# Regrouping when gathered expert rows are consumed in a five-tile streaming encoder step, and moving two small stages and a PSUM tile with it

## The chip, the cores and the metric

The kernel runs on one core of one Trainium2 chip. The metric is device time in microseconds (us) of one launch. Engines are named as in the profile: PE (matmuls), PEld (its weight loads), DVE, ACT, POOL (which issues the gathers) and SP (which issues the plain transfers).

## The reference, cut to what matters

One layer over 528 prompt rows (16 meta rows and 512) and 64 sample rows: a mixer (forgetting attention and a chunked recurrence), an output projection, and a product-key retrieval of single-neuron experts.

```python
q = (xb @ w_query).reshape(T, PEER_HEADS, 2, PEER_HALF)
s = jnp.einsum('thcd,hcnd->thcn', q, sub_keys)
sa, ia = lax.top_k(s[:, :, 0], PEER_TOPK)
sb, ib = lax.top_k(s[:, :, 1], PEER_TOPK)
...
top_s, top_j = lax.top_k(cand, PEER_TOPK)
eidx = jnp.take_along_axis(cidx, top_j, axis=-1)
gate = jax.nn.softmax(top_s.astype(jnp.float32), axis=-1).astype(xb.dtype)
act = jax.nn.gelu(jnp.einsum('thkd,td->thk', expert_u[eidx], xb), approximate=False)
return jnp.einsum('thk,thkd->td', gate * act, expert_v[eidx])
```

Each token chooses 8 x 16 = 128 experts. Each needs one row of `expert_u` (1024 floats) for a dot product with the token and one row of `expert_v` to be added up with a weight.

## The kernel before, in words

**Tiles.** Tile 0 holds the 64 sample rows and the 16 meta rows; tiles 1 to 4 hold 128 prompt rows each. For each tile in turn: attention in eight heads, the recurrence ("levels", "masks", four gram products), a norm, the output projection, a second norm, the query projection in two halves, the key scores, and the top-k on DVE that chooses the experts.

**Gathers.** The experts of tile t-1 are fetched and used while tile t is computed; those of tile 4 come after all tiles. One gather of POOL brings one row for each of 128 partitions, 512 KB. There are 576 gathers of u rows and 576 of v rows. They share a ring of 17 slots (`RING`) and are issued in one fixed order (`order`), which is built from the same tables that place their use. A gather waits until the slot's last row, 17 places earlier in the order, is used (`slot_free`). The gathers of tile t-1 can start only when DVE has written the indices (`chosen`, line 1586).

**Use.** A u row is used by one DVE instruction (`dot`, line 1340), which multiplies it with the token rows kept in PSUM tile PC and sums. After the tile's last dot, ACT applies gelu (line 789), DVE multiplies by the gates (`weights`, line 1357), and ACT copies the result into strips (line 762). A v row is used by PE: ACT makes a diagonal of its weights (line 769, eight slots, `RING_D`), and PE multiplies four rows at a time, called a quad (`weighted_quads`, line 995), into PD.

**Places.** `DOT_PLACES` says after which step of the tile's program how many dots of the 128 stand (half of them in tile 1, as tile 0 has 64 columns). `NEXT_PLACES` gives the quads of tile t-1 that run in tile t, `LEFT_PLACES` those of tile t-2 still left. DVE, ACT and PE each execute their own program in order, so what stands at a place is done before anything written behind it on that engine. Before the change the places are these:

```python
DOT_PLACES = [("start", 8)] + [(f"head{h}", 7) for h in range(HEADS)] + [
    ("levels", 5), ("masks", 5), ("gram1", 4), ("gram2", 4), ("out", 14), ("rows", 32)]
```

Tile 4's u rows, its v rows and what is left of tile 3's v rows are gathered and used after the last top-k (places "end", "last", "rest"), with no other work beside them.

**The second half of a tile.** DVE finishes the state update (1485) and the norm (1494 to 1501). PE turns the rows (1173) and runs the output projection (1184, into PB), DVE adds the residual (1512) and scales (1517), PE turns again (1195), runs the first half of the query projection (1205, into PB) and the second half (1184, into PA), turns the queries (1217) and makes the scores (1226). Weight rows stream through five slots loaded by SP. ACT evacuates between these steps (874, 878, 881, 884, 889) and supplies the root for the norms (686, 687).

## Time and profile before

| | |
|---|---|
| median of 3 runs | 2223.93 us (2222.15 to 2224.64) |
| the profiled execution's own time | 2224.64 us |
| its span, first to last instruction | 2222.4 us |
| busy over the span | PE 1229.6, DVE 1260.9, POOL 1151.0, ACT 371.9, PEld 540.3 us |
| moved by DMA | 722.03 MB, 325 GB/s over the span |

No engine is busy for more than 57% of the span. The page's slices show that the DMA engines are near full from about 670 us on, with a dip twice in each tile. Shares over the whole span do not tell what a stage waits for, so the rows below are by stage. A stage of a tile is named here by what it holds: attention (from the choice of the experts to the attention's result), recurrence (to the state update), projections (to the start of the top-k), top-k (to the next choice), and the tail after the last choice.

### The profile page before, as it was taken

How to read it: one execution, taken by the hardware profiler on the slowest of the kernel's cores; microseconds unless marked ns; L12 is line 12 of the kernel's file. 1: busy time of each engine (PE TensorE's matmuls, PEld its weight loads, DVE VectorE, ACT ScalarE, POOL GpSimd, SP SyncE). 2: the span in 40 equal slices, each digit the busy share in tenths (PEclk: the TensorE clock that was granted, in tenths of full speed). 3: DMA queues.
4: the chain of work that ended last, by engine and by line, in shares of the span. 5: the costliest groups of instructions: out<-in, count | busy, mean ns of one | idle time of the engine just before them, and what ended most of it. 6: DMA issues, size and time to landing. Idle time of an engine off the chain costs nothing.

```text
span 2222.4 us, 15688 instructions
## 1 busy us (share of the span) xinstructions
PE 1229.6 (55%) x4932; PEld 540.3 (24%) x4932; DVE 1260.9 (57%) x2795; ACT 371.9 (17%) x1034; POOL 1151.0 (52%) x1197
## 2 busy tenths in 40 slices
PE   5899976435871456735554673555467222323554
PEld 2544443224320133301122230122322000000110
DVE  3345132586597697974438697444779655555001
ACT  1222111021130111211111121111113100001211
POOL 3012100072347754657775465777546477777773
PEclk8799997755995667965656797567678556565687
DMA  9212326295869989989998997999899799999997
GB/s 335 88 58 70 140 95 209 81 402 201 341 251 359 409 321 400 411 317 409 409 409 305 412 411 308 409 409 409 326 411 410 300 410 409 409 410 409 411 409 302
DMA packets 203825, 722.03 MB, mean 325 GB/s; under 512 B 23152, under 2 KB 25440, under 8 KB 202592
## 3 DMA queue, kind: packets, MB, share of 16 engines
q0 software_dynamic: 171552, 625.58, 71.7%
q1 hardware_dynamic: 32192, 95.45, 11.7%
q8 instruction: 40, 0.66, 0.1%
q14 instruction: 41, 0.34, 0.0%
HBM read 704.71 MB, written 15.70 MB: 324 GB/s over the span
## 4 chain that ended last, share of the span: by engine, by line
DVE 25%; PE 24%; DMA 23%; POOL 11%; issue 5%; ACT 3%; DVEq 0%; POOLq 0%; ACTq 0%
DMA arena<-peer_expert_v,idx_v 13%; POOL arena L559 6%; DMA arena<-peer_expert_u,idx_all 6%; DVE arena L1340 5%; POOL arena L553 5%; PE PD L915 4%; PE PB L1205 4%; PE PD L995 3%; PE PB L1184 3%; PE PA L1184 2%; DMA lev<-w_out 2%; DVE lev L1536 2%; DVE lev L1545 2%; DMA lev<-peer_w_query 2%; DVE w L1473 2%
## 5 line engine op out<-in xcount | busy, mean ns | idle before, releaser
L553 POOL DMA_INDIRECT arena<-peer_expert_u,idx_all x576 | 543.6, 944 | 522.6 <-DVE arena L1340 186.2
L1340 DVE SCALAR_TENSOR_TENSOR arena<-arena,PC 128x1024 f32<-128x1024 f32 x576 | 676.0, 1218 | 162.9 <-DMA arena<-peer_expert_u,idx_all 156.0
L995 PE MATMUL PD<-arena,diag_v 128*32 128x512 f32 x1792 | 376.9, 908 | 574.8 <-DMA arena<-peer_expert_v,idx_v 503.6
L559 POOL DMA_INDIRECT arena<-peer_expert_v,idx_v x576 | 550.2, 955 | 241.4 <-issue 150.0
L995 PEld LDWEIGHTS PD<-arena,diag_v 128*32 128x32 f32 x1792 | 80.5, 143 | 828.7 <-issue 828.4
L769 ACT ACTIVATE diag_v<-consts,gate_all 128x32 f32<-128x32 f32 x576 | 135.8, 309 | 510.1 <-PE PD L995 386.9
L915 PE MATMUL PD<-arena 128*128 128x512 f32 x384 | 174.3, 609 | 0.0
L1405 DVE TENSOR_TENSOR PA<-PA,consts 128x128 f32<-128x128 f32 (+4 forms) x56 | 14.0, 250 | 258.1 <-PE PA L1053 257.8
L995 PE MATMUL PA<-arena,diag_v 128*32 128x512 f32 x512 | 89.4, 833 | 75.5 <-DMA arena<-peer_expert_v,idx_v 75.5
L1184 PE MATMUL PB<-lev,rows_t 128*128 128x512 f32 x160 | 88.2, 711 | 18.8 <-DMA lev<-w_out 13.2
L915 PEld LDWEIGHTS PD<-arena 128*128 128x128 f32 x384 | 73.1, 195 | 85.5 <-issue 84.6
L809 ACT ACTIVATE w<-PA,small 64x576 f32<-64x576 f32 (+5 forms) x48 | 25.3, 528 | 372.7 <-DVE small L1408 366.9
L1205 PE MATMUL PB<-arena,rows_t 128*128 128x512 f32 (+1 forms) x160 | 81.5, 674 | 5.6 <-ACT rows_t L878 5.6
L1184 PE MATMUL PA<-lev,rows_t 128*128 128x512 f32 (+1 forms) x160 | 72.4, 600 | 4.9 <-DMA lev<-peer_w_query 4.9
L1600 DVE TENSOR_TENSOR lev<-lev,PD 128x1024 f32<-128x1024 f32 x1 | 1.2, 1222 | 126.8 <-PE PA L995 126.8
L1072 PE MATMUL PB<-v_pr,w 128*128 128x64 f32 (+1 forms) x224 | 49.5, 362 | 24.8 <-ACT w L828 24.8
L1135 PE MATMUL PA<-lev 128*128 128x128 f32 x248 | 46.4, 361 | 29.1 <-DVE w L1473 28.8
L1053 PE MATMUL PA<-k_pr,qa 128*16 128x16 f32 (+5 forms) x96 | 37.3, 488 | 34.1 <-issue 34.1
L1072 PEld LDWEIGHTS PB<-v_pr,w 128*128 128x128 f32 (+1 forms) x224 | 41.1, 253 | 57.9 <-ACT w L828 29.8
L995 PEld LDWEIGHTS PA<-arena,diag_v 128*32 128x32 f32 x512 | 19.1, 135 | 146.7 <-issue 146.7
L1135 PEld LDWEIGHTS PA<-lev 128*128 128x128 f32 x248 | 43.0, 267 | 39.4 <-issue 19.7
L1184 PEld LDWEIGHTS PB<-lev,rows_t 128*128 128x128 f32 x160 | 35.5, 230 | 69.3 <-issue 40.8
(269 smaller groups left out, 1459.6 us busy)
## 6 DMA issues: line engine op xcount, KB each, us to landing
lev<-w_out SPq DMA_DIRECT2D x40, 512.0 KB, 10.2
lev<-peer_w_query SPq DMA_DIRECT2D x40, 512.0 KB, 8.4
arena<-w_in SPq DMA_DIRECT2D x8, 2048.0 KB, 14.7
arena<-peer_expert_u,idx_all POOLq DMA_INDIRECT x576, 10.3
arena<-peer_expert_v,idx_v POOLq DMA_INDIRECT x576, 12.7
arena<-w_in POOLq DMA_DIRECT2D x4, 2048.0 KB, 8.8
act<-staged SPq DMA_DIRECT2D x4, 1796.0 KB
staged<-arena POOLq DMA_DIRECT2D x7, 1024.0 KB, 4.8
```

What stands on the lines that cost most here:

```text
L553: pool.indirect_dma_start(slot, None, peer_expert_u[0], bass.IndirectOffsetOnAxis(ap=idx_all[:, k:k + 1], axis=0)).then_inc(arrived, 16)
L559: pool.indirect_dma_start(slot, None, peer_expert_v[0], bass.IndirectOffsetOnAxis(ap=idx_v[:, k:k + 1], axis=0)).then_inc(arrived, 16)
L769: return eng.activation(diag_v[:, at * STRIP:(at + 1) * STRIP], consts[:, C_FOLD:C_FOLD + STRIP], ACT.Copy, scale=gate_all[:, k:k + 1])
L915: last = pe.matmul(out, x[:, c * P:(c + 1) * P], weights[:, c, :], start=(c == 0), stop=(c == DC - 1))
L995: ins = pe.matmul(psum[c * STRIP:(c + 1) * STRIP, half * 512:(half + 1) * 512], diag_v[:, at * STRIP:(at + 1) * STRIP], ring[v_place[n + i ...
L1072: last = pe.matmul(attended(t)[0:m, h * HD:(h + 1) * HD], w2[0:k, at:at + m], value_rows(t, q0, i, k, h // (HEADS // KV_HEADS)), start=(i ...
L1135: pe.matmul(psum[:, l * P:(l + 1) * P], both, both, start=True, stop=True)
L1184: last = pe.matmul(out[:, half * 512:(half + 1) * 512], rows_t[:, c % DC * P:c % DC * P + n], w_out_sb[:, slot, half * 512:(half + 1) * 51 ...
L1205: last = pe.matmul(PB[0:nq, half * 512:half * 512 + 512], rows_t[:, c * P:c * P + nq], w_query_sb[:, c, half * 512:half * 512 + 512], star ...
L1340: eng.scalar_tensor_tensor(out=slot, in0=slot, scalar=1.0, in1=h2_dots[:, :], op0=ALU.mult, op1=ALU.mult, accum_out=out).then_inc(free, 1)
L1473: eng.tensor_reduce(w1[:, D + HW + h * P:D + HW + (h + 1) * P], masked[:, c0:D].rearrange("p (l q) -> p q l", q=P), AX_X, ALU.add).then_in ...
L1536: eng.max_index(idx[:, i, 0:8], val[:, i, 0:8], values[i])
```

## The change

Dots: all 128 of a tile now stand in the attention and the recurrence, none behind them. Quads: the next tile's get places behind the norm, the output projection and each half of the query projection, and two more in the top-k; what is left for the tile after is 12 quads and not 22. Gelu moves on ACT from behind the queries' evacuation to behind the last gram place; `weights` on DVE moves from behind the last dots to just behind the state update. The second half of the query projection goes to PC and no longer to PA, for which PE waits until the tile's dots are done, and the scores go to PA and PB in place of PB and PA.

```diff
-DOT_PLACES = [("start", 8)] + [(f"head{h}", 7) for h in range(HEADS)] + [
-    ("levels", 5), ("masks", 5), ("gram1", 4), ("gram2", 4), ("out", 14), ("rows", 32)]
-LEFT_PLACES = [("start", 2)] + [(f"head{h}", 2) for h in range(HEADS)] + [
-    ("levels", 1), ("masks", 1), ("gram1", 1), ("gram2", 1)]
-NEXT_PLACES = [("top", 10)]
+DOT_PLACES = [("start", 9)] + [(f"head{h}", 11) for h in range(HEADS)] + [
+    ("levels", 8), ("masks", 9), ("gram1", 7), ("gram2", 7)]
+LEFT_PLACES = [("start", 1)] + [(f"head{h}", 1) for h in range(HEADS)] + [
+    ("levels", 1), ("masks", 1), ("gram1", 1)]
+NEXT_PLACES = [("norm", 2), ("rows", 2), ("pq0", 2), ("pq1", 2), ("top", 12)]
...
-            if t > 1:
-                first, left, quads_before = values_before(t - 2) + n_next, SLOTS - n_next, 0
-                of_tile = (values_before(t - 1) - first) // QUAD
+            if t > 2:
+                taken = values_before(t - 2) + n_next
                 for place, quads in LEFT_PLACES:
-                    taken = of_tile * quads_before * QUAD // left
-                    quads_before += quads
-                    values_at[t, place] = range(first + taken * QUAD, first + of_tile * quads_before * QUAD // left * QUAD)
-                assert values_at[t, place].stop == values_before(t - 1)
+                    values_at[t, place] = range(taken, taken + quads * QUAD)
+                    taken += quads * QUAD
+                assert taken == values_before(t - 1)
...
# ACT
                 for place in ("masks", "gram1", "gram2"):
                     diagonals(t, place)
                     item_evacs(t, place)
+                if t:
+                    gelu(t - 1)
...
-                eng.activation(w1[0:nq, D:2 * D], PA[0:nq, :], ACT.Copy).then_inc(pq_evac, 1)
+                eng.activation(w1[0:nq, D:2 * D], PC[0:nq, :], ACT.Copy).then_inc(pq_evac, 1)
                 diagonals(t, "pq1")
-                for n, psum in enumerate((PB, PA)):
+                for n, psum in enumerate((PB, PC)):
...
-                if t:
-                    gelu(t - 1)
                 diagonals(t, "top")
...
# PE
                 weighted_quads(PD, t, "pq0")
                 pe.wait_ge(ho_evac, t + 1)
+                if t:
+                    pe.wait_ge(u_free, columns_of(t - 1)[-1] + 1)
                 for c in range(DC, 2 * DC):
-                    streamed(c, PA[0:nq, :], nq)
+                    last = streamed(c, PC[0:nq, :], nq)
                 weighted_quads(PD, t, "pq1")
...
-                for n, psum in enumerate((PB, PA)):
+                for n, psum in enumerate((PA, PB)):
                     pe.wait_ge(qt_evac, 2 * t + n + 1)
...
# DVE
                 item_sigmoids(t, "norm")
+                if t:
+                    eng.wait_ge(top_done, t)
+                    weights(t - 1)
...
-                some_dots(t, "out")
...
-                some_dots(t, "rows")
-                if t:
-                    eng.wait_ge(top_done, t)
-                    weights(t - 1)
```

The calls `diagonals(t, ...)` on ACT and `weighted_quads(PD, t, ...)` on PE at "norm", "rows", "pq0" and "pq1" are in the code already; before the change the tables give them nothing.

## Rows read from the trace of the kernel before

**Rows 1.** Busy time by stage; columns: window, length, engines, granted PE clock, DMA share, GB/s.

```profile
438.70:485.00 46.30, 19.56 (x68) 14.48 (x69) 40.24 (x87) 6.35 (x32) 34.90 (x37) 0.50 0.96 373
485.00:537.90 52.90, 23.39 (x106) 21.67 (x104) 34.74 (x63) 8.03 (x6) 15.78 (x16) 0.56 0.60 214
537.90:613.40 75.50, 57.74 (x160) 28.11 (x160) 40.93 (x77) 12.96 (x19) 26.31 (x28) 0.83 0.86 331
613.40:669.50 56.10, 38.43 (x172) 12.48 (x172) 55.05 (x224) 15.00 (x49) 23.12 (x23) 0.90 0.67 248
669.50:787.10 117.60, 42.81 (x168) 20.42 (x168) 83.34 (x160) 12.07 (x49) 88.62 (x95) 0.62 1.00 395
787.10:841.20 54.10, 27.69 (x124) 18.80 (x124) 45.82 (x83) 10.10 (x15) 28.07 (x29) 0.69 0.84 307
841.20:917.60 76.40, 58.13 (x160) 28.04 (x160) 61.55 (x114) 12.96 (x18) 43.33 (x46) 0.83 1.03 411
...
973.90:1164.70 190.80, 88.92 (x405) 32.64 (x405) 86.11 (x159) 25.93 (x105) 144.07 (x153) 0.61 1.01 400
1164.70:1225.90 61.20, 31.14 (x169) 20.58 (x168) 46.02 (x83) 12.54 (x23) 31.65 (x33) 0.64 0.84 315
1225.90:1306.40 80.50, 58.42 (x160) 28.64 (x160) 61.48 (x112) 12.92 (x18) 43.43 (x47) 0.83 1.03 411
...
1748.50:2222.40 473.90, 168.49 (x864) 34.09 (x864) 178.26 (x290) 60.96 (x234) 325.16 (x344) 0.64 0.99 395
```

**Rows 2.** Timeline of DVE over one head of tile 1: start, duration, instruction.

```profile
454.05 0.29 DVE L1405 TENSOR_TENSOR PA<-PA,consts 128x128 f32<-128x128 f32 x1
...
454.79 1.21 DVE L1340 SCALAR_TENSOR_TENSOR arena<-arena,PC 128x1024 f32<-128x1024 f32 x1
...
455.92 1.22 DVE L1340 SCALAR_TENSOR_TENSOR arena<-arena,PC 128x1024 f32<-128x1024 f32 x1
...
458.21 0.30 DVE L1405 TENSOR_TENSOR PA<-PA,consts 128x128 f32<-128x128 f32 x1
```

**Rows 3.** Timeline of DVE in the recurrence, tiles 1 and 3; brackets: idle before, releaser.

```profile
499.19 4.79 DVE L1455 TENSOR_TENSOR lev<-lev,w 128x256 f32<-128x256 f32 x14 [1.83 <-ACT lev L855]
...
509.37 1.23 DVE L1471 TENSOR_TENSOR w<-PA,level_masks 128x1024 f32<-128x1024 f32 x1 [1.71 <-PE PA L1136]
...
523.51 1.23 DVE L1471 TENSOR_TENSOR w<-PA,level_masks 128x1024 f32<-128x1024 f32 x1 [1.47 <-PE PA L1136]
...
1195.78 1.23 DVE L1471 TENSOR_TENSOR w<-PA,level_masks 128x1024 f32<-128x1024 f32 x1 [3.55 <-PE PA L1136]
```

**Rows 4.** Timeline of tile 4: from the state update to the norm's root.

```profile
1609.04 1.28 ACT L686 ACT_TABLE_LOAD   x1
1610.24 1.12 DVE L1485 SCALAR_TENSOR_TENSOR state<-state,small,PB 128x128 f32<-128x128 f32 x4 [3.13 <-PE PB L1164]
...
1614.44 0.21 ACT L687 ACTIVATE small<-small 128x4 f32<-128x4 f32 x1
```

**Rows 5.** Timeline of tile 4 at the top-k's start: strips, diagonals, three quads.

```profile
1691.48 3.82 ACT L762 ACTIVATE gate_all<-dots_all 32x32 f32<-32x32 f32 x16 [0.43 <-DVE dots_all L1357]
...
1695.33 1.81 ACT L769 ACTIVATE diag_v<-consts,gate_all 128x32 f32<-128x32 f32 x8
...
1696.43 6.96 PE L995 MATMUL PD<-arena,diag_v 128*32 128x512 f32 x48 [4.34 <-ACT diag_v L769]
```

**Rows 6.** Timeline of tile 4 in the projections: root, second turn, an evacuation.

```profile
1648.80 0.20 ACT L687 ACTIVATE small<-small 128x1 f32<-128x1 f32 x1
...
1651.15 1.97 PE L1195 MATMUL PA<-consts,rows 128*128 128x128 f32 x8 [6.61 <-DVE rows L1517]
...
1686.20 1.03 ACT L884 ACTIVATE w<-PA 128x1024 f32<-128x1024 f32 x1 [14.68 <-PE PA L1184]
```

**Rows 7.** Timeline of PE in tile 2's attention: one quad.

```profile
769.76 6.05 PE L995 MATMUL PD<-arena,diag_v 128*32 128x512 f32 x16 [12.52 <-DMA arena<-peer_expert_v,idx_v]
```

More of the change, by code:

```diff
@@ L1209, in _ @@
                 pe.wait_ge(ho_evac, t + 1)
+                if t:
+                    pe.wait_ge(u_free, columns_of(t - 1)[-1] + 1)
                 for c in range(DC, 2 * DC):
-                    streamed(c, PA[0:nq, :], nq)
+                    last = streamed(c, PC[0:nq, :], nq)
                 weighted_quads(PD, t, "pq1")
-                for n, psum in enumerate((PB, PA)):
+                for n, psum in enumerate((PB, PC)):
                     pe.wait_ge(pq_evac, 2 * t + n + 1)
@@ L1219, in _ @@
                 pe.wait_ge(keys_in, 16 * (t + 1))
-                for n, psum in enumerate((PB, PA)):
+                for n, psum in enumerate((PA, PB)):
                     pe.wait_ge(qt_evac, 2 * t + n + 1)
@@ L1223, in _ @@
                         i = n * PH + m
-                        out = psum[:, :] if t else PB[n * N_SAMPLE:(n + 1) * N_SAMPLE, :]
+                        out = psum[:, :] if t else PA[n * N_SAMPLE:(n + 1) * N_SAMPLE, :]
                         last = pe.matmul(out[:, m * NKEY:(m + 1) * NKEY], queries_t[n][:, m * P:m * P + nq],
@@ L1527, in _ @@
                 ph = top_heads(t)
-                scores = [(PB, PA)[i // PH][:, (i % PH) * NKEY:(i % PH + 1) * NKEY] for i in range(2 * ph)]
+                scores = [(PA, PB)[i // PH][:, (i % PH) * NKEY:(i % PH + 1) * NKEY] for i in range(2 * ph)]
                 def sixteen(values, left, val, idx, read=None):
```

## The prediction, made before the changed kernel was run

> **What bounds the kernel now.** I read the page first: no engine is busy for more than 57% of the span, and the chain that ended last is shared among DVE, PE, DMA and POOL. So the answer lies in the stages. I cut the timeline at five events per tile (experts chosen, attention done, state updated, top-k begun, next choice) and asked for each stretch's busy times and DMA rate [rows 1].
>
> The tail after the last choice is bound by gathers: 344 of them (all that POOL issues there) in 473.9 us at 395 GB/s. At the best rate that a stage of this length of time shows, 411 GB/s, one gather of 524,288 bytes takes 1.28 us; at the tail's 395 it takes 1.33 us. The attention of tiles 2 and 3 is bound in the same way (395 and 400 GB/s).
>
> The other stages need a closer look. In the projections the DMA engines run at 411 GB/s in tiles 2 and 3, which looks like a bound. But tile 1 moves only 331 GB/s there and takes 75.5 us, tile 2 takes 76.4 and tile 3 80.5 [rows 1]. So some 75 us of this stage is a chain of PE, ACT and DVE steps that depend on each other, and full DMA queues add about 5 us in tile 3 (weight rows that come late). In the timeline the residual add, the scaling and the top-k all start when PE has finished, never when a dot has: the 46 dots of this stage lie under PE's work. In the recurrence the rate falls to 214 to 315 GB/s while DVE is the engine that the steps wait for. The top-k is DVE work alone, 55.05 of 56.10 us.
>
> **The change, stage by stage.** Counts of gathers used, before and after, come from the tables of places. Tile 1: 104, then 128 (24 more). Tile 2: 192, then 208 (16 more). Tiles 3 and 4: 256 both. Tail: 344, then 304.
>
> *Tail.* 40 gathers fewer. Everything there waits for gathers, so 40 x 1.28 = 51.2 us go (53 at 1.33). Take -51.2.
>
> *Attention.* In tile 1 a head has 5 dots for 3. DVE is the pace there: one head lasts 4.16 us, 454.05 to 458.21, of which a dot takes 1.13 to 1.14 [rows 2]. Five dots make 6.4 us, just over the five gathers' 5 x 1.28; 8 heads x 2 dots x 1.14 = +18.2. In tile 2 the stage uses 97 gathers for 80 (before: 16 of 24 left v rows among them; after: u rows alone). At 17 x 1.28 it grows by 21.8; but the heads no longer wait for quads, such as the one that waited 12.52 us for its rows and took 6.05 [rows 7]. Without them the stage is the first landing and 97 gathers in a row, about 5 + 97 x 1.28 + 1.3 = 130.5, so +13 (bounds 10 and 21.8). In tiles 3 and 4 a head has 11 dots and 1 quad for 7 dots and 2 quads, 15 gathers both; only "start" loses 3. That is -3.8 each. Sum: 18.2 + 13 - 7.6 = +23.6.
>
> *Recurrence.* Dots here stand between steps of DVE on which PE and ACT wait. They are free only as far as DVE idles behind them. In tiles 2 to 4 there are 31 dots for 18, 13 x 1.14 = 14.8. Tile 3 has 3.55 us of idle before its first mask [rows 3], which takes that much: +11.3, and the same for tile 4; I see no such idle in tile 2: +14.8. Tile 1 has 20 dots for 8: levels 2 more (2.3, less 1.83 idle), masks 2 more (2.3 less 1.71), gram1 1 more (under the 1.47), gram2 7 more, as the last place takes what rounding left (8.0 less 1.47) [rows 3]: +7.6. Sum: +45.0. What is queued behind these dots is the whole chain of the tile, so nothing hides them. If all idle were lost it would be 13.7 + 3 x 14.8 = 58; if DMA set this stage, near zero, but at 214 to 315 GB/s it does not [rows 1].
>
> *Projections.* The dots that leave were covered, so their going gives nothing but the 5 us of late weight rows in tiles 3 and 4, since gathers are then fewer beside them. What comes in stands on the path, at four places:
>
> Norm: behind the state update ACT now has to copy 16 strips (3.82 us) and make 8 diagonals (1.81) [rows 5] before it reaches the root that DVE waits for. The root came 14.65 - 11.36 = 3.3 us after the state update, with its first table load of 1.28 done ahead of time [rows 4]; now the load stands behind the diagonals. 0.6 for the weights, 3.82, 1.81, and 3.0 for two loads and two activations give 9.2, so +5.9 (tile 1 has 8 strips: +4.0). The two quads lie under this on PE.
>
> Rows: the diagonals are behind the second root on ACT, so the first quad can start about 1.1 us after it; two quads at 6.96/3 = 2.32 us [rows 5] end 5.8 us after the root, where the turn now starts 2.15 us after it (1649.00 to 1651.15 [rows 6]). +3.7.
>
> pq0 and pq1: PE finishes a projection, ACT evacuates it (1.03 us, [rows 6]), makes four diagonals (0.9), PE runs two quads (4.64), and only then comes the next projection, or the turning of the queries, which both started at once before. +6.7 each.
>
> Together 5.9 + 3.7 + 13.4 = 23.0 per tile, 21.1 in tile 1; less 5 in tiles 3 and 4: 21.1 + 23 + 18 + 18 = +80.1.
>
> The Trainium skill (ScalarE: Activation LUTs, What ACT_TABLE_LOAD costs) puts a switch of tables at 1283 ns and a drain of about 1380 ns. The load in this trace takes that 1.28 us [rows 4]; by the page's 2.66 us the norm would lose another 1.4 us per tile, 5.5 in all.
>
> *The rest.* The top-k's 12 quads run beside DVE's 56 us: 17 gathers are ahead, 31 x 1.28 = 40 us follow, some 12 us to land, so they end about when the next tile starts. I take 0; 1 or 2 us per tile is possible. The PSUM tiles swap with waits that are long satisfied: 0. Moving gelu up costs nothing, as ACT idles at the end of the recurrence, and it came no later than PE's scores before.
>
> Sum: -51.2 + 23.6 + 45.0 + 80.1 = +97.5. The profiled execution took 2224.64 us, 0.7 above the median of the runs; 2224.6 + 97.5 = 2322.
>
> **Rivals.**
>
> *The quads in the projections are hidden* (PE and ACT fit them into idle). PE does idle, 6.61 us before the second turn [rows 6], and ACT for most of the stage. Then only the dots count: 23.6 + 45.0 - 10 - 51.2 = +7, 2232 us. Against it: the diagonals on ACT come behind the very event that ends the idle time.
>
> *DMA sets the time of every tile, so the change is faster.* The 411 GB/s of the projections and the shares of 0.96 to 1.03 [rows 1] speak for it. Moved gathers would then fill the dips and the added steps would hide behind transfers: tiles stay as they are, the tail gives 51.2, 2173 us. It holds if what is added to a tile is under 51.2/4 = 12.8 us; at more, the kernel is slower. Against it: tile 1's projections at 331 GB/s are as long as tile 2's.
>
> *The quads run on a slow PE.* The quad in tile 2's attention took 6.05 us [rows 7], at a granted clock of 0.62 for that stage against 0.83 in the projections [rows 1]. The new places stop PE for a few microseconds four times a tile. If the six quads on the path take 3.6 us and not 2.3, 6 x 1.3 x 4 = 31 more: 2353 us; the 6.05 would give 90 more. The Trainium skill (TensorE: Matmul & The Clock Gate, HAM oscillation) warns of just this, waits that throttle PE again. Of the trace's stages only those with waits on gathers show the low clock.
>
> **How the numbers follow.** Chances: forecast 0.70, slow quads 0.13, hidden quads 0.10, DMA-bound 0.05, an unlisted gain 0.02. A range from 2278 (half of the quads' cost hidden) to 2362 (slow quads and one or two us per top-k) leaves out 0.2. A measurement of this kernel tells about 0.2% (4.4 us) from no change. Hidden quads at +7 lie near that bound, so of their 0.10 I give 0.04 to the same. Faster 0.06, same 0.04, slower 0.90.
>
> **What would show it.** The tail should be some 51 us shorter at an unchanged rate. Each tile's recurrence should be 8 to 15 us longer with DVE nearly without idle time. The projections should be 95 to 99 us long at far less than 411 GB/s, with PE waiting for line 769 before the second projection and before the queries' turn, and DVE waiting 6 us more for the norm's root. The top-k should stay at 56 us. I am wrong if the projections stay at 76 to 80 us (quads hidden), or if the attention of tiles 3 and 4, which I keep at the gathers' pace, turns out to grow with 11 dots a head.

## The result and the profile after

| | before | after |
|---|---|---|
| median of 3 runs, us | 2223.93 (2222.15 to 2224.64) | 2331.40 (2318.58 to 2331.51) |
| the profiled execution's own time, us | 2224.64 | 2327.78 |
| its span, us | 2222.4 | 2325.5 |
| moved by DMA | 722.03 MB, 325 GB/s | 722.03 MB, 310 GB/s |

The change makes the kernel slower: ratio 1.0467, interval 1.0424 to 1.0510, over all five executions of the kernel after (the two that the first row leaves out took 2327.78 and 2328.04 us). The medians are 107.5 us apart, the two profiled spans 103.1; stages are compared by the spans. The executions after differ by up to 13 us among themselves, those before by 2.5; why is not settled.

The stages of the kernel after, cut at the same events as [rows 1], in the same columns (window, length, busy time of PE, PEld, DVE, ACT and POOL, granted PE clock, DMA share, GB/s). Tile 1 has its attention, recurrence, projections and top-k, tiles 2 and 3 their first three, then come tile 4's projections and the tail. The ends of a window are rounded, so a length in the tables below can differ from its window's by 0.1:

```profile
437.40:501.70 64.30, 20.90 (x75) 15.82 (x76) 58.79 (x119) 6.34 (x32) 48.50 (x52) 0.50 0.98 384
501.70:560.60 58.90, 19.88 (x99) 18.27 (x97) 48.23 (x87) 8.29 (x7) 28.24 (x30) 0.62 0.82 309
560.60:663.70 103.10, 84.45 (x290) 33.95 (x292) 8.84 (x21) 22.35 (x62) 30.55 (x32) 0.93 0.67 250
663.70:719.90 56.20, 29.80 (x141) 8.94 (x140) 55.11 (x224) 8.57 (x27) 15.34 (x15) 0.84 0.50 202
719.90:851.50 131.60, 30.86 (x104) 22.74 (x104) 124.10 (x226) 9.55 (x34) 99.31 (x106) 0.50 1.01 398
851.50:919.40 67.90, 19.64 (x92) 18.54 (x92) 60.61 (x109) 7.74 (x6) 37.71 (x40) 0.58 0.93 355
919.40:1016.70 97.30, 74.17 (x292) 30.83 (x296) 8.93 (x21) 24.16 (x70) 28.54 (x31) 0.87 0.71 262
...
1073.00:1260.00 187.00, 62.45 (x276) 28.39 (x273) 122.44 (x226) 18.39 (x69) 140.77 (x150) 0.59 1.01 401
1260.00:1331.10 71.10, 28.41 (x154) 19.43 (x152) 60.72 (x109) 11.77 (x20) 40.81 (x43) 0.67 0.94 361
1331.10:1429.40 98.30, 74.63 (x292) 31.41 (x296) 8.91 (x20) 24.16 (x70) 28.90 (x31) 0.87 0.74 272
...
1746.70:1845.40 98.70, 75.26 (x292) 31.48 (x296) 8.87 (x20) 24.16 (x70) 29.31 (x31) 0.86 0.74 274
...
1901.70:2325.50 423.80, 128.58 (x704) 27.21 (x704) 178.23 (x290) 51.24 (x194) 286.63 (x304) 0.64 0.98 392
```

Set against [rows 1], the tail gives back 50.1 us and three kinds of stage take 154.5 (the start before the first choice is 1.3 shorter, the top-k's are unchanged):

| after minus before, us | tile 1 | 2 | 3 | 4 | sum | predicted |
|---|---|---|---|---|---|---|
| attention | +18.1 | +14.0 | -3.9 | -0.4 | +27.8 | +23.6 |
| recurrence | +6.0 | +13.8 | +10.0 | +12.7 | +42.5 | +45.0 |
| projections | +27.6 | +20.9 | +17.7 | +18.0 | +84.2 | +80.1 |
| tail | | | | | -50.1 | -51.2 |

The projections show what changed kind. In tiles 2 to 4 they moved 411 GB/s in 76 to 81 us [rows 1] and now move 262 to 274 in 97 to 99, with DVE busy for 9 us of them. The kernel moves the same bytes in all; in this stage the DMA engines now wait for slots that quads on PE's path free (in tile 4 POOL stands idle for 23.71, 13.47 and 14.97 us, each time until a quad's matmuls have ended).

Tile 4's projections in the timeline of the kernel after (start, duration, instruction; in brackets the idle time before it and what ended it), which answers to [rows 4] to [rows 6]:

```profile
1746.88 3.81 ACT L760 ACTIVATE gate_all<-dots_all 32x32 f32<-32x32 f32 x16 [2.58 <-DVE dots_all L1357]
1750.72 1.80 ACT L767 ACTIVATE diag_v<-consts,gate_all 128x32 f32<-128x32 f32 x8
1751.83 5.88 PE L993 MATMUL PD<-arena,diag_v 128*32 128x512 f32 x32 [6.44 <-ACT diag_v L767]
1752.54 1.28 ACT L684 ACT_TABLE_LOAD   x1
1753.84 0.20 ACT L684 ACTIVATE small<-small 128x4 f32<-128x4 f32 x1
1754.06 1.28 ACT L685 ACT_TABLE_LOAD   x1
1755.36 0.21 ACT L685 ACTIVATE small<-small 128x4 f32<-128x4 f32 x1
1755.59 0.16 DVE L1256 TENSOR_TENSOR small<-small 128x4 f32<-128x4 f32 x1 [7.22 <-ACT small L685]
...
1784.21 0.20 ACT L685 ACTIVATE small<-small 128x1 f32<-128x1 f32 x1
1784.32 1.79 ACT L767 ACTIVATE diag_v<-consts,gate_all 128x32 f32<-128x32 f32 x8
...
1785.41 6.15 PE L993 MATMUL PD<-arena,diag_v 128*32 128x512 f32 x32 [5.46 <-ACT diag_v L767]
...
1791.49 1.10 PE L1193 MATMUL PA<-consts,rows 128*128 128x128 f32 x8
...
1793.70 14.00 PE L1203 MATMUL PB<-arena,rows_t 128*128 128x512 f32 x32 [1.11 <-ACT rows_t L878]
...
1807.74 1.02 ACT L881 ACTIVATE w<-PB 128x1024 f32<-128x1024 f32 x1 [14.09 <-PE PB L1203]
1808.66 1.79 ACT L767 ACTIVATE diag_v<-consts,gate_all 128x32 f32<-128x32 f32 x8
1809.74 5.34 PE L993 MATMUL PD<-arena,diag_v 128*32 128x512 f32 x32 [2.04 <-ACT diag_v L767]
...
1815.01 8.85 PE L1182 MATMUL PC<-lev,rows_t 128*128 128x512 f32 x20
```

Read it as a chain. ACT makes strips, diagonals and only then the root for which DVE waits 7.22 us. Behind the second root (1784.41) the diagonals let PE begin two quads at 1785.41; they last 6.15 us, and the turn comes 7.1 us after the root where it came 2.15 after it [rows 6]. Between the two halves of the query projection (1807.70 to 1815.01) PE first waits 2.04 for ACT and then runs two quads, 7.3 us in all, where nothing stood.

### The profile page after: what moved, and what is told of

It reads as the page before. It is cut to its first block, busy times and chain, and to the rows that moved or that the text cites. A ratio compares the mean times of both kernels' runs of the same rounds, so it can differ in the third digit from the quotient of the medians.

```text
span 2325.5 us, 15684 instructions
## 1 busy us (share of the span) xinstructions
PE 1178.6 (51%) x4932; PEld 533.8 (23%) x4932; DVE 1261.6 (54%) x2795; ACT 364.3 (16%) x1030; POOL 1156.6 (50%) x1197
## 2 busy tenths in 40 slices
DMA packets 203825, 722.03 MB, mean 310 GB/s; under 512 B 23152, under 2 KB 25440, under 8 KB 202592
## 3 DMA queue, kind: packets, MB, share of 16 engines
q1 hardware_dynamic: 32192, 95.45, 11.1%
## 4 chain that ended last, share of the span: by engine, by line
DVE 28%; PE 24%; DMA 22%; POOL 9%; issue 4%; ACT 4%; DVEq 0%; POOLq 0%; ACTq 0%
DMA arena<-peer_expert_v,idx_v 13%; DVE arena L1340 10%; POOL arena L551 6%; PE PD L993 6%; DMA arena<-peer_expert_u,idx_all 5%; PE PD L913 4%; PE PB L1203 3%; POOL arena L557 3%; PE PB L1182 2%; PE PC L1182 2%; DMA lev<-w_out 2%; DMA lev<-peer_w_query 2%; DVE lev L1534 1%; DVE lev L1543 1%; DVE w L1473 1%
## 5 line engine op out<-in xcount | busy, mean ns | idle before, releaser
L557 POOL DMA_INDIRECT arena<-peer_expert_v,idx_v x576 | 556.9, 967 | 482.5 <-PE PD L993 287.4
L1340 DVE SCALAR_TENSOR_TENSOR arena<-arena,PC 128x1024 f32<-128x1024 f32 x576 | 677.1, 1217 | 98.7 <-DMA arena<-peer_expert_u,idx_all 90.5
L993 PE MATMUL PD<-arena,diag_v 128*32 128x512 f32 x1792 | 346.0, 852 | 598.8 <-DMA arena<-peer_expert_v,idx_v 530.0
L993 PEld LDWEIGHTS PD<-arena,diag_v 128*32 128x32 f32 x1792 | 80.4, 140 | 823.6 <-issue 823.1
L1531 DVE MAX8 lev<-PA 128x8 f32<-128x128 f32 x40 | 8.4, 281 | 280.6 <-PE PB L1226 241.8
L993 PE MATMUL PA<-arena,diag_v 128*32 128x512 f32 x512 | 85.4, 797 | 80.8 <-DMA arena<-peer_expert_v,idx_v 80.8
L1070 PE MATMUL PB<-v_pr,w 128*128 128x64 f32 (+1 forms) x224 | 55.4, 396 | 112.5 <-ACT w L826 112.5
L913 PEld LDWEIGHTS PD<-arena 128*128 128x128 f32 x384 | 73.0, 195 | 85.3 <-issue 84.4
L1182 PE MATMUL PB<-lev,rows_t 128*128 128x512 f32 x160 | 77.6, 638 | 16.3 <-DMA lev<-w_out 10.7
L1070 PEld LDWEIGHTS PB<-v_pr,w 128*128 128x128 f32 (+1 forms) x224 | 46.3, 283 | 145.9 <-ACT w L826 119.7
L1182 PE MATMUL PC<-lev,rows_t 128*128 128x512 f32 (+1 forms) x160 | 73.1, 603 | 8.5 <-DMA lev<-peer_w_query 8.5
L1203 PE MATMUL PB<-arena,rows_t 128*128 128x512 f32 (+1 forms) x160 | 72.7, 614 | 5.6 <-ACT rows_t L878 5.6
L1514 DVE TENSOR_TENSOR w<-w,PB 128x1024 f32<-128x1024 f32 (+1 forms) x5 | 6.1, 1220 | 103.3 <-PE PB L1182 103.3
## 6 DMA issues: line engine op xcount, KB each, us to landing
arena<-w_in SPq DMA_DIRECT2D x8, 2048.0 KB, 13.8
arena<-peer_expert_v,idx_v POOLq DMA_INDIRECT x576, 11.1
act<-staged SPq DMA_DIRECT2D x4, 1796.0 KB, 10.2
```

The source lines that it names most:

```text
L557: pool.indirect_dma_start(slot, None, peer_expert_v[0], bass.IndirectOffsetOnAxis(ap=idx_v[:, k:k + 1], axis=0)).then_inc(arrived, 16)
L913: last = pe.matmul(out, x[:, c * P:(c + 1) * P], weights[:, c, :], start=(c == 0), stop=(c == DC - 1))
L993: ins = pe.matmul(psum[c * STRIP:(c + 1) * STRIP, half * 512:(half + 1) * 512], diag_v[:, at * STRIP:(at + 1) * STRIP], ring[v_place[n + i ...
L1070: last = pe.matmul(attended(t)[0:m, h * HD:(h + 1) * HD], w2[0:k, at:at + m], value_rows(t, q0, i, k, h // (HEADS // KV_HEADS)), start=(i ...
L1182: last = pe.matmul(out[:, half * 512:(half + 1) * 512], rows_t[:, c % DC * P:c % DC * P + n], w_out_sb[:, slot, half * 512:(half + 1) * 51 ...
L1203: last = pe.matmul(PB[0:nq, half * 512:half * 512 + 512], rows_t[:, c * P:c * P + nq], w_query_sb[:, c, half * 512:half * 512 + 512], star ...
```

## The experiments

Every kernel was timed against the kernel before on the same chip. The stage lengths of the profiled executions in us (attention, recurrence and projections, each for tiles 1 to 4, then the tail; one execution of each kernel; a top-k takes 56.1 to 57.0 in every tile of every kernel):

| kernel | attention | recurrence | projections | tail | span |
|---|---|---|---|---|---|
| before | 46.3 117.6 190.9 189.0 | 52.9 54.1 61.1 59.7 | 75.5 76.4 80.6 80.8 | 473.9 | 2222.4 |
| after | 64.4 131.6 187.0 188.6 | 58.9 67.9 71.1 72.4 | 103.1 97.3 98.3 98.8 | 423.8 | 2325.5 |
| rec_dots | 46.6 116.4 189.0 192.0 | 53.2 69.1 69.9 70.2 | 73.4 77.3 81.2 80.7 | 474.0 | 2255.8 |
| early_diag | 65.1 132.7 185.3 187.9 | 58.6 68.0 70.5 72.4 | 90.9 87.6 87.0 88.7 | 424.5 | 2284.0 |
| tile0_top | 65.5 143.2 185.1 184.9 | 58.5 68.0 71.1 70.7 | 72.0 96.8 94.1 97.8 | 423.7 | 2294.7 |
| weights_early | 64.6 132.7 187.2 184.6 | 58.6 68.0 72.2 70.7 | 99.9 91.4 90.8 95.0 | 424.5 | 2303.4 |
| all_three (weights_early again) | 65.2 133.0 187.1 187.9 | 58.6 68.0 71.0 71.0 | 103.7 94.6 91.3 94.5 | 424.4 | 2314.6 |
| no_pq | 65.5 133.4 208.0 206.7 | 58.3 67.9 72.3 72.0 | 81.0 79.8 79.5 79.3 | 444.8 | 2308.4 |
| after_all | 65.1 143.8 185.4 186.2 | 58.6 68.0 72.2 72.0 | 72.2 84.5 85.4 84.4 | 424.5 | 2264.8 |
| top12 | 46.8 111.8 190.9 192.5 | 52.4 59.3 60.4 59.0 | 75.5 74.0 74.5 76.2 | 463.7 | 2201.7 |
| top12_heads | 46.9 111.5 180.5 179.2 | 52.6 54.2 60.6 59.2 | 75.2 75.8 80.4 80.5 | 463.7 | 2183.9 |
| top12_tile0 | 47.1 106.1 180.9 182.0 | 52.3 55.2 61.1 58.4 | 75.5 75.2 80.8 81.7 | 463.7 | 2182.5 |
| top14_tile0 | 47.0 106.3 177.3 179.0 | 52.3 55.2 60.8 59.1 | 75.4 75.2 80.8 80.4 | 462.4 | 2177.0 |
| out23 | 46.3 107.0 181.3 183.0 | 53.1 51.0 54.5 53.8 | 75.4 81.7 84.7 84.7 | 465.6 | 2188.7 |

**rec_dots: the recurrence's dots alone, in the kernel before.**

```diff
-    ("levels", 5), ("masks", 5), ("gram1", 4), ("gram2", 4), ("out", 14), ("rows", 32)]
+    ("levels", 8), ("masks", 9), ("gram1", 7), ("gram2", 7), ("out", 14), ("rows", 19)]
```

> The kernel before with 13 of its dots moved from behind the output projection ("rows" 32, now 19) to the recurrence (31 dots there for 18, 14 for 8 in tile 1). Nothing else moves, the tail stays. Serial-chain theory (the prediction's): in tiles 2 to 4 the recurrence grows by 13 x 1.14 = 14.8 us less 3.6 of idle in two of them, in tile 1 by about 1, and nothing comes back in the projections, where the dots were covered: +35 to +45 us, 2260 to 2268 us. DMA-bound theory: every tile moves the same bytes, so 2224 within 5 us.

Measured 2261.32 us (2258.08 to 2266.02), ratio 1.0184 (1.0167 to 1.0201), as the serial-chain theory had it. By stage, tile 2's projections and tile 3's recurrence:

```profile
852.60:929.90 77.30, 58.49 (x160) 28.39 (x160) 46.65 (x87) 12.96 (x18) 30.98 (x33) 0.83 0.98 394
1175.20:1245.10 69.90, 29.88 (x169) 17.94 (x168) 60.80 (x108) 12.53 (x23) 43.01 (x46) 0.70 0.97 374
```

DVE is busy for 14.8 us more in tile 3's recurrence than in [rows 1] and the stage is 8.8 longer; over tiles 2 to 4 the recurrence grows by 34.3, and the projections, which lost 13 dots each, give nothing back (+0.9, +0.6, -0.1). So these dots were free under PE's work and are paid in the chain of the recurrence, less what DVE idled there, and this part of the change is slower alone. That speaks against the DMA-bound rival: it had the moved gathers fill dips, and they do (374 GB/s for 315), without paying.

**early_diag: the diagonals ahead of what PE waits for, in the kernel after.** On ACT, those for "rows" stand before the second root, those for "pq0" behind the second turn's evacuation, those for "pq1" behind the first half's.

```diff
-                inverse_root(1)
                 diagonals(t, "rows")
+                inverse_root(1)
                 eng.wait_ge(h2t_done, t + 1)
                 eng.activation(rows_t[:, :], PA[:, :], ACT.Copy).then_inc(h2t_evac, 1)
+                diagonals(t, "pq0")
...
-                diagonals(t, "pq0")
+                diagonals(t, "pq1")
...
-                diagonals(t, "pq1")
```

> The changed kernel, but ACT makes the diagonals of the places rows, pq0 and pq1 ahead of the event that PE waits for and not behind it. Serial-chain theory: PE's wait ahead of the quads goes at three places. At rows (5.45 us of idle before the quads) the quads then run under DVE's norm, up to 5 us less per tile; at pq0 and pq1 about 2 us each: 7 to 9 us per tile, 28 to 36 us in all, 2292 to 2303 us, and PE's idle before line 993 in the projections near zero. If the quads were already hidden, or if PE work alone counted: 2331 within 5 us.

Measured 2286.76 us (2286.08 to 2293.45), ratio 1.0301 (1.0284 to 1.0318): 44.6 under the median of after, 41.5 by the spans, more than expected. PE's waits in tile 4's projections (engine and line, releaser: total, times, longest), first the kernel after, then this one:

```profile
PE PD L993 <- ACT diag_v L767: 16.0, 4, 6.4
```

```profile
PE PD L993 <- ACT diag_v L767: 6.4, 1, 6.4
...
PE PA L1193 <- DVE rows L1519: 3.0, 1, 3.0
```

Three of the four waits for diagonals are gone; at "rows" PE now finishes the quads and waits 3.0 us for DVE's scaled rows instead. Its timeline there:

```profile
1747.73 3.64 PE L993 MATMUL PD<-arena,diag_v 128*32 128x512 f32 x32
...
1754.41 1.20 PE L1193 MATMUL PA<-consts,rows 128*128 128x128 f32 x8 [3.04 <-DVE rows L1519]
...
1756.72 16.65 PE L1203 MATMUL PB<-arena,rows_t 128*128 128x512 f32 x32 [1.11 <-ACT rows_t L878]
```

The same two quads take 3.64 us for 6.15, and those at pq0 and pq1 3.64 for 5.34, which the expectation had not counted; but the query projection behind the first two takes 16.65 for 14.00. The section on the hardware returns to this.

**tile0_top: tile 0's 16 quads all in tile 1's top-k, in the kernel after.**

```diff
             for place, quads in NEXT_PLACES:
+                quads = quads if t > 1 else (place == "top") * SLOTS // 2 // QUAD
```

> The changed kernel, but in tile 1 all 16 quads of tile 0 stand in the top-k, none in the projections. Theory (a quad of tile 0 is slow, 3.5 to 4.8 us, as its rows go to two strips of the array and not to four, and stands on the path in the projections): the projections of tile 1 fall from 103.1 us to about 74 to 76, the top-k of tile 1 or the start of tile 2 grows by 5 to 15 us: -12 to -24 us, 2307 to 2319 us. Rival (slow because PE is on its low clock after waits): quads in the top-k, with the rows there and PE busy, would take 2.3 us each as in later tiles, and the top-k would not grow.

Measured 2305.27 us (2296.84 to 2308.05), ratio 1.0378 (1.0361 to 1.0396): tile 1's projections fall from 103.1 to 72.0, tile 2's attention, which takes over quads and gathers, grows by 11.6. The median is 26.1 under that of after, a little more than expected. Why tile 1 had been dearer than the others is in the timeline of PE in the kernel after (tile 1; norm, rows, pq0):

```profile
563.86 9.37 PE L993 MATMUL PD<-arena,diag_v 128*32 128x512 f32 x32 [4.53 <-ACT diag_v L767]
...
597.37 9.68 PE L993 MATMUL PD<-arena,diag_v 128*32 128x512 f32 x32 [5.45 <-ACT diag_v L767]
...
625.23 7.06 PE L993 MATMUL PD<-arena,diag_v 128*32 128x512 f32 x32 [2.05 <-ACT diag_v L767]
```

and in tile0_top, in tile 1's top-k, over which the mean granted clock is 1.00:

```profile
633.70:690.60 56.90, 42.75 (x192) 12.88 (x192) 55.79 (x223) 13.75 (x53) 42.08 (x39) 1.00 0.96 360
```

```profile
656.67 3.63 PE L994 MATMUL PD<-arena,diag_v 128*32 128x512 f32 x16 [1.75 <-DMA arena<-peer_expert_v,idx_v]
```

At the full clock a quad of tile 0 takes 3.63 us, one of a later tile 3.64 / 2 = 1.82. So the low clock is not why tile 0's quads are slow, as the rival had it, though it adds to them (9.37 for two at the norm). Tile 0 has 64 rows, so its quads address two 32-column strips of the array in turn (`strips_of` is 2), the others four. That strips cause the factor of two is an inference from the code; the two durations are measured.

**weights_early: `weights` ahead of the state update on DVE, the strips ahead of that stage's evacuation on ACT, in the kernel after.**

```diff
# ACT, in diagonals
-                    if i == 0:
+                    if i == 0 and place != "norm":
                         strip_weights(tile)
# ACT, before the wait for ho_done
+                if values_at.get((t, "norm")):
+                    strip_weights(t - 1)
# DVE, from behind the state update to ahead of it
+                if t:
+                    eng.wait_ge(top_done, t)
+                    weights(t - 1)
```

> The changed kernel with the multiplication by the gates on DVE moved ahead of the state update, where DVE waits 3.13 us for PE, and the copies of the strips on ACT ahead of the evacuation that follows, so that only 8 diagonals still stand between that evacuation and the norm's root. Theory (strips and diagonals ahead of the root cost 5.6 us per tile, 4 in tile 1): the norm comes 3.5 to 4.5 us sooner in tiles 2 to 4 and about 2 in tile 1, 12 to 16 us in all, 2315 to 2320 us. Rival (PE's quads at that place set the time anyway): they start sooner too, so no less; if something else sets it, 2331 within 5 us.

Measured 2313.64 us (2305.52 to 2318.25, 6 runs), ratio 1.0436 (1.0417 to 1.0454): 17.8 under the median of after. The strips' 3.8 us leave the path of the norm. The spans' projections fall by 3.2, 5.9, 7.5 and 3.8.

**all_three: the kernel of weights_early once more.** It shows how far two executions of one kernel differ:

> A single look at the kernel of weights_early beside it, to see how far two executions of it differ; the same time within 0.3% is expected.

Measured 2316.79 us in one execution, 0.14% from weights_early's median. But the two profiled spans are 11.2 us apart (2303.4 and 2314.6), and single stages of the same kernel by up to 3.8 (tile 1's projections 99.9 and 103.7, tile 4's attention 184.6 and 187.9). A difference of under some 4 us in one stage therefore counts only where it comes again in other tiles or kernels. The gain of weights_early is shown by its median; how it spreads over the tiles is not.

**no_pq: no quads between the parts of the query projection, in the kernel after.** The four quads of each tile go back to the attention; the rest is unchanged.

```diff
-LEFT_PLACES = [("start", 1)] + [(f"head{h}", 1) for h in range(HEADS)] + [
+LEFT_PLACES = [("start", 1)] + [(f"head{h}", 1 + h % 2) for h in range(HEADS)] + [
...
-NEXT_PLACES = [("norm", 2), ("rows", 2), ("pq0", 2), ("pq1", 2), ("top", 12)]
+NEXT_PLACES = [("norm", 2), ("rows", 2), ("top", 12)]
```

> The changed kernel without quads behind the two halves of the query projection; four more quads are left over for the attention of the tile after (12 of its heads' quads for 8). Theory: the projections fall by 13 to 15 us in each of four tiles (two quads, two waits for diagonals), and 16 gathers more stand in the attention of tiles 3 and 4 and in the tail, 20.5 us each: -56 and +61, about even, 2325 to 2340 us. If the quads had been hidden under the projections: +61, 2392 us. If the attention hid the gathers: -56, 2275 us.

Measured 2311.72 us (2310.58 to 2317.45), ratio 1.0405 (1.0388 to 1.0423): faster than expected. What went to the attention of tiles 3 and 4 (+21.0, +18.1) and to the tail (+21.0) is as expected, 16 gathers each at 1.28 being 20.5. The projections fell by 22.1, 17.5, 18.8 and 19.5, and not by the two breaks of 7.3 alone. Of the rest of tile 3's 18.8 (4.2), 3.3 is in the second half of the query projection, in the windows of after and of no_pq:

```profile
1398.80:1416.00 17.20, 14.77 (x35) 5.72 (x32) 0.00 (x0) 0.01 (x1) 5.63 (x6) 1.00 0.89 327
```

```profile
1373.20:1387.10 13.90, 13.90 (x35) 6.20 (x34) 0.00 (x0) 1.02 (x1) 0.00 (x0) 1.00 0.34 113
```

With the quads in between, the slots that they free start six gathers of POOL (5.63 us of issuing) beside the weight rows, and PE waits for weight rows three times: 17.2 us for 13.9. A quad on the path can thus cost a second time, by the transfers that it sets off beside weight rows.

**after_all: early_diag, weights_early and tile0_top together.** The edits are those above.

> The changed kernel with the three mends together: diagonals early, weights early, tile 0's quads in the top-k. They gave 44, 18 and 26 us one by one, of which some 15 us in tile 1's projections are given twice or thrice: 2255 to 2268 us. The recurrence stays 6 to 13 us per tile longer than before the change, and the kernel stays slower than the kernel before by 1.5 to 2%; if the quads and not the dots were the whole cause, it would be level with it or faster.

Measured 2266.95 us (2263.80 to 2272.63), ratio 1.0199 (1.0179 to 1.0220). The three edits take back 60.7 of the 103.1 us of the spans, and 42.4 are left. Tile 3's projections:

```profile
1299.70:1385.00 85.30, 71.49 (x292) 30.61 (x296) 8.88 (x19) 21.28 (x55) 29.49 (x31) 0.92 0.81 313
```

They stand at 85.3 us, 4.8 over before, and the recurrences of tiles 2 to 4 at 68 to 72 as in after. From before's spans: projections -3.3, +8.1, +4.8, +3.6; recurrence +5.7, +13.9, +11.1, +12.3; attention +18.8, +26.2, -5.5, -2.8; tail -49.4. The recurrence's +43.0 alone is as much as the whole loss by the spans, 42.4; attention (+36.7) and projections (+13.2) are about what the tail gives back.

**top12, top12_heads, top12_tile0, top14_tile0: quads into the top-k alone, in the kernel before.** The top-k is DVE's, at 248 GB/s in tile 1 [rows 1]: neither PE nor DMA sets its length. First two more quads there, taken from the recurrence by the table:

```diff
 LEFT_PLACES = [("start", 2)] + [(f"head{h}", 2) for h in range(HEADS)] + [
-    ("levels", 1), ("masks", 1), ("gram1", 1), ("gram2", 1)]
-NEXT_PLACES = [("top", 10)]
+    ("levels", 1), ("masks", 1)]
+NEXT_PLACES = [("top", 12)]
```

> The kernel before with 12 quads in the top-k for 10 and 20 left over for 22; dots, gelu and weights stay where they were. Theory: the top-k is 56 us of DVE alone with DMA at 248 to 350 GB/s, so 8 more gathers there cost nothing, and each stage bound by gathers that held them (attention of tiles 2, 3 and 4, and the tail) loses 8 x 1.28 = 10.2 us: -30 to -41 us, 2183 to 2194 us. Rival (the quads end after the next choice and hold up PE's turn and the exponentials of the next tile): up to 10 us per tile comes back, 2200 to 2224 us.

Measured 2201.01 us (2199.63 to 2203.85), ratio 0.9903 (0.9886 to 0.9920): 1% faster, but by less than expected, and not where it was expected. The tail lost its 10.2, the attention of tiles 3 and 4 nothing (190.9 as before, and 192.5): the eight gathers of a tile had left the recurrence, which does not wait for them. What did get shorter is the stage behind it, the projections of tiles 2 to 4, by 2.4, 6.1 and 4.6: in tile 3 PE's wait for the output projection's weight rows falls from 5.6 to 1.5 us. Against that, tile 2's recurrence is 5.2 longer; that is not explained. The next kernel keeps the recurrence's quads and takes two from the heads:

```diff
-LEFT_PLACES = [("start", 2)] + [(f"head{h}", 2) for h in range(HEADS)] + [
+LEFT_PLACES = [("start", 2)] + [(f"head{h}", 1 if h % 4 == 3 else 2) for h in range(HEADS)] + [
     ("levels", 1), ("masks", 1), ("gram1", 1), ("gram2", 1)]
-NEXT_PLACES = [("top", 10)]
+NEXT_PLACES = [("top", 12)]
```

> As top12, but the two quads per tile that move to the top-k leave the attention (two heads with 1 quad for 2) and not the recurrence. Theory: top12 gave 10.2 us in the tail and little elsewhere because its 8 gathers left a stage that DVE sets; the attention of tiles 3 and 4 is bound by gathers and loses 8 x 1.28 = 10.2 us each (181 and 179 us), while the late weight rows in the projections come back (5 us in two tiles): 2184 to 2196 us. Rival (the attention is not bound by gathers alone): attention 187 to 191 us, 2201 within 5 us.

Measured 2187.53 us (2186.16 to 2192.98), ratio 0.9859 (0.9838 to 0.9881). Tile 3's top-k and, ahead of it, its attention:

```profile
967.10:1147.60 180.50, 91.90 (x417) 35.45 (x418) 85.62 (x160) 26.41 (x100) 136.31 (x145) 0.62 1.02 405
...
1288.60:1344.90 56.30, 27.92 (x176) 6.52 (x176) 55.25 (x224) 16.85 (x65) 36.25 (x32) 0.85 1.02 410
```

145 gathers for 153, so 10.3 us less, in a stage that is at the gathers' pace, as expected; the projections are back at 80.4, and the top-k carries 410 GB/s at its old 56.3 us. The same with tile 0's 16 quads in tile 1's top-k:

```diff
-                first, left, quads_before = values_before(t - 2) + n_next, SLOTS - n_next, 0
+                first, left, quads_before = values_before(t - 2) + (n_next if t > 2 else SLOTS // 2), SLOTS - n_next, 0
...
             for place, quads in NEXT_PLACES:
+                quads = quads if t > 1 else (place == "top") * SLOTS // 2 // QUAD
```

> As top14_tile0 but 12 quads in the top-k of tiles 2 to 4, all 16 of tile 0 in tile 1. It tells what tile 0's move gives and what the 13th and 14th quad give. top12_heads took 2187.5 us and top14_tile0 2178.5 us, and the attention of tile 3 was only 3.2 us shorter with 8 gathers fewer, of tile 4 not at all, and the tail 1.3 us: so the gain should be tile 0's, 5 us of it in tile 2's attention, and this kernel should take 2178 to 2184 us.

Measured 2182.04 us (2179.41 to 2184.75), ratio 0.9810 (0.9793 to 0.9826): tile 2's attention falls by 5.4 more. And with 14 quads there, one or two a head, and the same edits for tile 0:

```diff
+LEFT_PLACES = [("start", 2)] + [(f"head{h}", 1 + h % 2) for h in range(HEADS)] + [
...
+NEXT_PLACES = [("top", 14)]
```

> The kernel before with 14 quads in the top-k (all 16 of tile 0 in tile 1) and 18 left over, the four fewer taken from the attention. Theory: attention of tiles 3 and 4 and the tail lose 16 x 1.28 = 20 us each, tile 2 loses the 24 gathers of tile 0 (20 us of them in attention) and gets back some 11 us at its start as tile 0's quads end after the choice; with 14 quads the others end some 9 us after theirs, which comes back too: about -40 us, 2170 to 2190 us. Rival (quads that end late hold up the exponentials and the next tile by more than the gathers give): slower than top12_heads.

Measured 2178.47 us (2174.86 to 2179.62), ratio 0.9806 (0.9786 to 0.9825), the fastest kernel of the study, 2% below before; it is not to be told from top12_tile0. Tile 3's attention, recurrence and top-k:

```profile
963.50:1140.90 177.40, 85.14 (x401) 32.63 (x402) 85.22 (x160) 26.31 (x97) 133.04 (x142) 0.67 1.03 409
1140.90:1201.70 60.80, 30.97 (x169) 20.40 (x168) 45.92 (x82) 12.54 (x23) 31.49 (x33) 0.67 0.83 310
...
1282.50:1339.30 56.80, 28.77 (x176) 6.50 (x176) 55.75 (x223) 15.33 (x66) 39.42 (x36) 0.85 1.02 410
```

Of tile 3, only the recurrence, at 310 GB/s, still moves less than the DMA engines can. The 13th and 14th quad give little: of the 20 us expected of tile 3's attention, tile 4's and the tail each, 13.6, 10.0 and 11.5 came, hardly more than with 12 quads (10.0, 7.0 and 10.2 in top12_tile0). With 12 the top-k already moved 410 GB/s, which leaves it no room.

**out23: dots out of the recurrence, into the output projection, in top14_tile0.** The opposite of rec_dots, in the hope that what rec_dots cost can be earned.

```diff
-    ("levels", 5), ("masks", 5), ("gram1", 4), ("gram2", 4), ("out", 14), ("rows", 32)]
+    ("levels", 5), ("masks", 2), ("gram1", 1), ("gram2", 1), ("out", 23), ("rows", 32)]
```

> top14_tile0 with the reverse of the change's move: 9 of the 18 dots of the recurrence go behind the first turn ("out" 23 for 14), where PE works 24 us and DVE is done 11 us before it. Theory: a dot in the recurrence costs its 1.14 us (less where DVE idled), behind the turn it is covered: recurrence 6 to 10 us shorter per tile (tile 1 half of it). What DMA says against it: the projections of tiles 3 and 4 already run at 411 GB/s, and 9 gathers more there are 11.5 us, which may come back in them. So 2178 less 15 to 35 us, 2143 to 2163 us, with a projections stage up to 6 us longer; if DMA bounds the two stages together, 2178 within 5 us.

Measured 2195.88 us (2190.95 to 2197.27), ratio 0.9871 (0.9855 to 0.9888): slower than top14_tile0 by 17 us, and above both expected ranges. Tile 3's recurrence and projections:

```profile
1148.50:1203.00 54.50, 28.41 (x169) 18.02 (x168) 35.88 (x64) 12.54 (x23) 25.65 (x27) 0.72 0.77 279
1203.00:1287.70 84.70, 58.09 (x160) 28.09 (x160) 74.02 (x132) 12.30 (x15) 52.35 (x56) 0.82 1.03 412
```

The recurrence does give its dots' time back (60.8 to 54.5), but it also issues six gathers fewer (27 for 33), 7.7 us of transfer at 1.28, and the other stages of the tile are full at 409 to 412 GB/s. In tile 3 the projections take 3.9 us more and the attention another 3.9 (4.3 and 4.0 in tile 4); the tail takes 3.2 more. So DMA does bound the other stages, as the second theory said, but that theory put the loss at nothing and it is 17 us. A dot can be free of DVE's chain and still cost its 1.28 us of transfer.

## Why the prediction was right

The forecast was +97.5 us, 2322; the spans show +103.1, the runs 2331.4, inside the range. Direction, the stages that pay and the waits in them came out as reasoned. One term was mis-sized by 6.5 us and several by one to three and a half, and within the projections of tiles 3 and 4 errors of opposite sign cancelled, so that part of the closeness is luck.

*Tail*: 40 gathers fewer, -50.1 for -51.2. *Attention*: tile 1 +18.1 for +18.2, tile 2 +14.0 for +13 (131.6 us, 398 GB/s), tile 3 -3.9 for -3.8. Tile 4 gave -0.4 for -3.8; no run isolates it, and tile 4's attention varies from 184.6 to 188.6 among weights_early, tile0_top, early_diag and after, which have the same tables for it. Tiles 3 and 4 did not grow with 11 dots a head, which would have been a sign of being wrong.

*Recurrence*: +42.5 for +45.0; rec_dots alone shows that it is the dots (+34.3 in tiles 2 to 4, predicted 37.4). One sign did not come: DVE is not nearly without idle time. In tile 3 it idles for 10.4 of 71.1 us, where it was 15.2 of 61.2, so the dots filled 4.8 us of idle and not 3.55. In tile 1 rec_dots puts 6.7 us of dots more there (DVE busy 41.39 for 34.74) and pays 0.3 for them; after puts 13.5 more there and pays 6.0.

*Projections*: +84.2 for +80.1. The parts in tile 4, for which +18 was predicted:

| step | predicted | measured | from |
|---|---|---|---|
| norm's root later | +5.9 | +5.6 | DVE waits 7.22 before L1256; state update's start to root's end 10.0, before 4.4 |
| rows: quads before the turn | +3.7 | +5.0 | root to turn 7.1, before 2.15 |
| pq0, pq1 | +6.7 each | +7.3 each | 1807.70 to 1815.01 |
| two turns | 0 | -1.8 | 1.10 each, before 1.97 |
| first half of the query projection | 0 | -2.2 | 14.00, before 16.22 |
| output projection: late weight rows | -5 | -1.9 | PE's wait for them 3.19, before 5.13 |
| output projection: its matmuls | 0 | -2.7 | PE busy 15.96, before 18.66 |
| second half of the query projection | 0 | +1.2 | weight rows beside released gathers |

These add to 17.8, and the stage grew by 18.0. The -5 was a step that failed in kind: the output projection did get 4.6 us shorter, but for the most part because PE had a higher granted clock: the norm's quads run just ahead, and PE idles 0.89 us before the turn where it idled 7.57. The first 20 matmuls of it in tile 4, before and after:

```profile
1620.70:1631.50 10.80, 10.75 (x20) 4.51 (x20) 10.80 (x21) 1.28 (x1) 8.06 (x10) 0.82 1.03 413
```

```profile
1760.80:1769.70 8.90, 8.85 (x20) 3.71 (x20) 0.00 (x0) 1.24 (x1) 3.75 (x4) 1.00 0.92 364
```

In all, faster turns and projections gave back 6.7 us in this tile, which the sum did not have. They made up for late weight rows that stayed (3.1) or were new (1.2) and for quads that took longer than predicted (2.5).

The mis-sized term is tile 1's: +27.6 for +21.1. The prediction took 2.32 us for every quad. Tile 0's quads take 3.5 or more (9.37, 9.68 and 7.06 for two), so the norm cost 6.3 for 4.0 (the turn now waits for the quads, not for DVE), rows 8.4 for 3.7, and pq0 and pq1 9.0 each for 6.7; about half of the excess of 11.6 came back by the clock. The trace of before had the row for it, in tile 1's top-k, 96 matmuls, which are six such quads:

```profile
615.70 20.99 PE L995 MATMUL PD<-arena,diag_v 128*32 128x512 f32 x96 [2.36 <-ACT diag_v L769]
```

*Rivals.* Hidden quads (2232) fell by the 16.0 us of waits and the breaks of 7.3; early_diag shows how much of the cost was the supply of diagonals (41.5 us) and after_all that the rest stays. DMA-bound (2173) fell for this change, as rec_dots shows; in out23 the stages beside the recurrence are full, and there its price for a gather holds. Slow quads (2353) was half right: at "rows" a quad takes 3.1 us, not 2.3. But the time came back in the turn and the projection behind, which the rival did not see. Its reading that only stages with waits on gathers show the low clock was wrong: the recurrences stand at 0.56 to 0.69 [rows 1], and the turns in the projections at 0.50 (below), where PE waits for DVE.

*Table loads.* By the sum the norm would lose 5.9, and it lost 5.6: both table loads and both activations take 3.03 us, 1752.54 to 1755.57, with loads of 1.28. The drain of about 1.38 us that the Trainium skill adds (ScalarE: Activation LUTs, What ACT_TABLE_LOAD costs) would have made 7.3; it is not in this trace, and the measurement decides.

## What to carry to other kernels

Price a piece of background work by what bounds the stage it goes to: the same dot was free under PE's projection, cost up to its full 1.14 us in DVE's recurrence, and cost its 1.28 us of transfer where the DMA engines were full. Fill stages in which neither its engine nor the DMA engines are the bound (here the top-k: 1.4% for a few entries of two tables, 2% with tile 0's quads, and no more once it moves 410 GB/s too) and take it from the stages at the gathers' pace, which rates by stage show and the share over the whole span does not. Where a helper engine prepares an operand (ACT's diagonals), it must do so before the event that lets the main engine go on, or the main engine pays the helper's time at every break.

## What the runs showed of the hardware

**Work in a gap of PE paid for part of itself by the clock.** Windows over the second turn and over the first half of the query projection of tile 4, before the change (the granted clock is the first of the last three columns; 1.00 is 2.4 GHz, 0.50 is 1.2):

```profile
1651.20:1653.10 1.90, 1.90 (x8) 1.52 (x8) 1.90 (x3) 0.00 (x0) 0.60 (x1) 0.50 1.02 408
1654.20:1670.50 16.30, 16.27 (x33) 7.21 (x34) 16.30 (x31) 0.01 (x1) 12.34 (x14) 0.86 1.03 413
```

after it, the two quads at "rows" and the same half projection:

```profile
1785.40:1791.50 6.10, 6.09 (x33) 1.48 (x33) 1.11 (x1) 0.71 (x4) 1.88 (x2) 0.58 0.28 89
1793.70:1807.70 14.00, 14.00 (x32) 5.99 (x32) 0.00 (x0) 0.00 (x0) 3.99 (x5) 1.00 0.66 246
```

and in early_diag, where the quads run ahead of the wait:

```profile
1756.70:1773.40 16.70, 16.68 (x36) 7.09 (x40) 0.00 (x0) 1.66 (x8) 2.81 (x3) 0.84 0.50 202
```

After a wait of 5.5 or 6.6 us PE is granted mostly 1.2 GHz, and what comes first pays: before, the turn and the start of the projection; after, the quads. Once they had run, the turn and the projection had 2.4 GHz from the start. In early_diag the quads run at full clock (3.64 us for two) and PE then waits 3.0 us. The turn behind that wait still has 0.86 (1.20 us), but the first 4 us of the projection have 0.50. DMA load is not the cause: the quads after the change have 0.58 beside 89 GB/s, and the second half of tile 3's query projection before it has 1.00 beside 409 (1284.7 to 1300.5 us). The Trainium skill (TensorE: Matmul & The Clock Gate, HAM oscillation) describes a kernel in which waits for data throttle PE again and again; the rows agree in that the clock is low behind waits, here for DVE and ACT and not for data.

**A dot or a gather is a fixed price.** DVE's dot is 1217 ns on average in after and in the best kernel alike, with DMA at 310 and at 332 GB/s over the span, and a gather of 512 KB costs 1.25 to 1.31 us wherever gathers set the pace (50.1 / 40 in the tail of after, 10.3 / 8 in the attention of top12_heads, 21.0 / 16 in the tail of no_pq).
